# Delta heads of a two-layer trunk: where the next head's projection, the v convolution and the first q tap run

## What was changed

- Tiles 0 and 1 of the next head's k panel (16 of the 48 chunks of k and q) are made after the z panel, ahead of the turns, in banks 6 and 7, and ScalarE copies them to `raw_k` at once. 3 of the other 32 chunks go ahead of the second direction's values, and 29 stay in the tail, with a new `FILL`.
- The v convolution goes from the second direction's slots to the first's, with `kd[0]` as its output.
- ScalarE makes the first of the q taps, and sets `inv[0]` at the head of the first direction's substitution; VectorE did both.
- q is copied by tile instead of in one piece; the k convolution in the tail starts one step earlier.
- On TensorE, sums and transposes at the start of a head stand one half tile or one tile later; the transposes of v, the weights and the values behind the slots are put in another order.
- Buffers: `raw_k` is kept over the slots, so the slots' `xl`, the second state buffers and `part[0]` share a new `by_head`, and `rep[0]` moves by one buffer.

```diff
-    FILL = [4] * 6 + [3] * 4 + [2] * 6
+    FILL = [3] + [2] * 11 + [1] * 4
...
             eng.wait_ge(rep_full[d], 16 * h + 16)
-            eng.tensor_tensor(inv[:], unit, unit, ALU.mult).then_inc(sub_step[d], 1)
+            if d == 1:
+                eng.tensor_tensor(inv[:], unit_of(), unit_of(), ALU.mult).then_inc(sub_step[d], 1)
...
 TensorE, start of a head
+                pe.wait_ge(q_read, 3 * h + 2)
+                tile(2, 1, 0, KC // 2)
                 if not first:
                     pe.wait_ge(post_act, 2 * h - 1)
                     sums(6, dn.osq).then_inc(post_full, 1)
-                tile(2, 1, 0, KC // 2)
...
                 sums(7, dn.kd[0]).then_inc(l2_full, 1)
+                tile(3, 1)
                 if not first:
                     pe.wait_ge(post_step, 2 * h)
                 nine(1, dn.kn, None, True).then_inc(grp_full, 1)
-                tile(3, 1)
+                tile(3, 2)
                 pe.wait_ge(recip, 2 * h + 2)
                 read(READ_KTR)
                 spread(dn.kd[0]).then_inc(l2_full, 1)
-                tile(3, 2)
+                if more:
+                    pe.wait_ge(s.split_low.sem, 4 * h + (p0 + 5))
+                    buf = p0 % 2
+                    for t in range(2):
+                        for k in range(KC):
+                            mm = three_products(pe, psum[:, 6 + t, 0:TW], ...)
+                        mm.then_inc(grp_full, 1)
...
                 def turn_of(d, g):
                     pe.wait_ge(tt_init, 2 * h + (d + 1))
+                    if use < 2 and more:
+                        read((READ_K0, READ_K1)[use])
...
 TensorE, behind the slots
+                weights_of(0)
                 pe.wait_ge(t_upd, 2 * SLOTS * h + 2 * SLOTS)
                 nine(1, lambda n: blk(dn.kn, n), lambda n: blk(dn.qn, n)).then_inc(grp_full, 1)
+                weights_of(1)
+                read(READ_QK)
+                values_of(0)
                 read(READ_W1)
+                if more:
+                    ahead(4 * h + (p0 + 4), 2 * KC, 2 * KC + 3, h + 2)
+                pe.wait_ge(ub_ready, 2 * h + 1)
+                values_of(1)
+                fill(0)
...
 ScalarE
+                act.wait_ge(decay_act, 4 * h + 2)
+                act.activation(dn.qn[:], dn.raw["q"][:], ACT.Copy, scale=at_head(dn.conv, 0, h, 2)
+                               ).then_inc(conv_step["q"], 1)
                 if not first:
-                    act.wait_ge(decay_act, 4 * h + 2)
                     square_o(h)
...
+                act.activation(dn.inv[0][:], unit_of(), ACT.Copy).then_inc(sub_step[0], 1)
...
+                if more:
+                    for t in range(2):
+                        full((FULL_K0, FULL_K1)[t])
+                        evac_tile(dn.raw["k"], 6 + t, t).then_inc(grp_read, 1)
...
                 for c in range(SLOTS):
                     x_copy(1, c)
+                    if c == 1:
+                        act.wait_ge(conv_step["v"], 7 * h + 7)
+                        act.activation(dn.vf[:], dn.kd[0][:], ACT.Silu).then_inc(silu_done["v"], 1)
...
-                    if c == 7:
-                        silu("v", dn.vf, h + 1)
...
 VectorE
+            V_STEPS = {0: (0,), 1: (1,), 2: (2,), 3: (3,), 5: (4,), 6: (5,), 7: (6,)}
...
-                        if d == 1 and c < 7:
+                        if d == 0:
...
+                            for m in V_STEPS.get(c, ()):
+                                conv("v", dn.kd[0], h + 1, h, m)
...
-                k_steps = {3: (0,), 4: (1, 2), 5: (3, 4), 6: (5, 6)}
+                k_steps = {2: (0,), 3: (1, 2), 4: (3, 4), 5: (5, 6)}
```

More of the change, by code:

```diff
@@ L1516, in __init__ @@
         sb = s.placer("dn", s.x_at, s.rest + 75584)
-        raw_k, t0 = sb("raw_k", [P, T]), sb("t0", [P, T])
+        raw_k = sb("raw_k", [P, T])
+        t0, tt0 = sb("t0", [P, T]), sb("tt0", [P, T])
         self.raw = {"k": raw_k} | {n: sb(f"raw_{n}", [P, T]) for n in "qv"}
@@ L1529, in __init__ @@
         self.kd = [kd0, self.k_tok]
-        tt0, self.osum = sb("tt0", [P, T]), sb("osum", [P, T])
+        self.osum = sb("osum", [P, T])
         self.t, self.tt = [t0, self.v_tok], [tt0, self.osum]
-        self.xl = [raw_k[:, i * TW:(i + 1) * TW] for i in range(2)]
+        self.by_head = sb("by_head", [P, 2 * P + NT * BASE])
+        self.xl = [raw_k[:, 2 * TW:3 * TW], self.by_head[:, 0:TW]]
         self.bm = [sb(f"bm{i}", [P, TW])[:] for i in range(2)]
@@ L1537, in __init__ @@
         self.rep = [s.at(f"dn_rep{d}", [P, BASE, NT, BASE], F32, at)
-                    for d, at in enumerate((s.x_at, s.x_at + 4 * T * 14))]
+                    for d, at in enumerate((s.x_at + 4 * T, s.x_at + 4 * T * 15))]
         self.osq = self.v_tok
@@ L1552, in __init__ @@
         self.inv = [sb(f"inverse{d}", [P, NT, BASE]) for d in range(2)]
-        self.part = [sb(f"part{d}", [P, NT, BASE]) for d in range(2)]
-        self.state = [[sb(f"state{d}{i}", [P, P]) for i in range(2)] for d in range(2)]
+        self.part = [self.by_head[:, 2 * P:2 * P + NT * BASE].rearrange("p (n c) -> p n c", c=BASE),
+                     sb("part1", [P, NT, BASE])[:]]
+        self.state = [[sb(f"state{d}", [P, P])[:], self.by_head[:, d * P:(d + 1) * P]] for d in range(2)]
         self.conv = sb("conv", [P, 24, 4])
@@ L1738, in delta_stage, with full_count, read_count @@
     nc, psum, I, p0 = s.nc, s.psum, s.I, s.p0
-    FULL_KK, FULL_KTR, FULL_VTR, FULL_QK, FULL_W0, FULL_W1 = range(1, 7)
-    READ_KK, READ_V, READ_L2Q, READ_KTR, READ_Z, READ_VTR, READ_QK, READ_W0, READ_W1 = range(1, 10)
-    FULLS, READS = FULL_W1, READ_W1
-    FILL = [4] * 6 + [3] * 4 + [2] * 6
+    (FULL_KK, FULL_KTR, FULL_K0, FULL_K1, FULL_VTR, FULL_W0, FULL_QK, FULL_W1, FULL_Q0, FULL_Q1) = range(1, 11)
+    (READ_KK, READ_V, READ_L2Q, READ_KTR, READ_Z, READ_K0, READ_K1, READ_VTR, READ_W0, READ_QK, READ_W1
+     ) = range(1, 12)
+    FULLS, READS = FULL_Q1, READ_W1
+    def full_count(h, n, more):
+        return FULLS * h + (n if more or n < FULL_K0 else n - 2)
+    def read_count(h, n, more):
+        return READS * h + (n if more or n < READ_K0 else n - 2)
+    FILL = [3] + [2] * 11 + [1] * 4
     with ExitStack() as ctx:
@@ L1795, in at_head, with unit_of @@
             return t[:, ds(h + part * DN_H, 1), j:j + 1].rearrange("p a b -> p (a b)")
+        def unit_of():
+            return dn.unit[:].rearrange("p (o c) -> p o c", o=1).to_broadcast([P, NT, BASE])
         def substitute(eng, d, h):
@@ L1801, in substitute @@
             rep, inv, part = dn.rep[d], dn.inv[d], dn.part[d]
-            unit = dn.unit[:].rearrange("p (o c) -> p o c", o=1).to_broadcast([P, NT, BASE])
-            eng.tensor_tensor(inv[:], unit, unit, ALU.mult).then_inc(sub_step[d], 1)
+            if d == 1:
+                eng.tensor_tensor(inv[:], unit_of(), unit_of(), ALU.mult).then_inc(sub_step[d], 1)
             for i in range(BASE - 1):
@@ L1859, in body @@
                 for d in range(2):
-                    sp.dma_start(dn.state[d][0][:], I["state_delta"][d, ds(h, 1)].rearrange("a p n -> p (a n)")
+                    sp.dma_start(dn.state[d][0], I["state_delta"][d, ds(h, 1)].rearrange("a p n -> p (a n)")
                                  ).then_inc(s_loaded, 16)
@@ L1865, in body @@
                     for r in range(2):
-                        sp.dma_start(copies[r], dn.part[d][:].rearrange("p n c -> p (n c)")).then_inc(a_out[d], 16)
+                        sp.dma_start(copies[r], dn.part[d].rearrange("p n c -> p (n c)")).then_inc(a_out[d], 16)
                     sp.wait_ge(a_out[d], 32 * h + 32)
@@ L1936, in kd @@
                 def kd(d):
-                    if d == 1:
+                    if d == 0:
+                        pool.wait_ge(silu_done["v"], h + 1)
+                    else:
                         pool.wait_ge(kg_ready, 2 * h + 2)
@@ L1943, in decayed @@
                 def decayed():
-                    pool.wait_ge(grp_read, READS * h + READ_QK)
+                    pool.wait_ge(grp_read, read_count(h, READ_QK, more))
                     mul(dn.pt[1][:], dn.pt[1][:], dn.qk[:]).then_inc(pt_ready[1], 1)
@@ L1975, in body @@
                     masked(0, c)
+                split(h, 4)
                 if not first:
@@ L1980, in body @@
                     masked(0, c)
-                split(h, 4)
                 for c in range(SLOTS):
@@ L1987, in body @@
                         decayed_q(1)
-                    if c == 5:
+                    if c == 6:
                         kd(0)
@@ L2038, in ahead @@
                         pe.wait_ge(s.split_low.sem, p + (j + 1))
-                    if m == 24:
+                    if m == (24 if k_reads == 1 else 40):
                         pe.wait_ge(k_read, k_reads)
@@ L2045, in ahead @@
                         mm.then_inc(s.panel_used.sem, 1)
+                    elif m in (31, 39) and k_reads > 1:
+                        mm.then_inc(grp_full, 1)
             ahead(p0, 0, 48, 1)
@@ L2064, in read @@
```

(115 more changed lines are left out.)

## What the kernel has to compute

```python
def odd_mixer(h, w_in, conv_w, a_log, dt_bias, o_norm, w_out, s0):
    qkv, z, ab = jnp.split(h @ w_in, [DN_QKV, DN_QKV + DN_HV], axis=-1)
    qkv = jax.nn.silu(centred_conv(qkv, conv_w)).astype(jnp.float32)     # 4 taps per channel
    q, k, v = jnp.split(qkv, [DN_HK, 2 * DN_HK], axis=-1)
    q = l2norm(q.reshape(B, T, DN_HEADS, DN_DK)) * (DN_DK ** -0.5)
    k = l2norm(k.reshape(B, T, DN_HEADS, DN_DK))
    ...
    o_f, s_f = chunk_gated_delta(q, k, v, g[:, :, 0], beta[:, :, 0], s0[:, 0])   # forward
    o_b, s_b = chunk_gated_delta(q[:, ::-1], ...)                                # backward
    o = rmsnorm(o_f + o_b[:, ::-1], o_norm) * jax.nn.silu(z...)
```

## The kernel as it stood

| | before |
|---|---|
| median time of 3 runs | 3774.64 us |
| profiled execution: time / span | 3779.03 us / 3777.3 us |
| granted TensorE clock, mean | 0.949 |
| TensorE busy (matmul) | 3345.6 us (89%) |
| VectorE busy | 1943.7 us (51%) |
| ScalarE busy | 1030.9 us (27%) |
| GpSimd busy | 1125.7 us (30%) |

### Its profile

The page is one execution under the profiler, slowest core; times in us unless marked ns, Lnnn a source line. Parts: engine busy times, 40 slices in busy tenths (PEclk is TensorE's granted clock), DMA queues, the critical chain, the costliest instruction groups (busy, mean ns, idle before and its releaser), DMA issues. The chain is left out here.

```text
span 3777.3 us, 51814 instructions
## 1 busy us (share of the span) xinstructions
PE 3345.6 (89%) x20310; PEld 3189.6 (84%) x20310; DVE 1943.7 (51%) x2759; ACT 1030.9 (27%) x1573; POOL 1125.7 (30%) x797
## 2 busy tenths in 40 slices
PE   4984699899999999689889889889888999999996
PEld 2972589799999999578788778789787999999995
DVE  8757653643443344855665764765746122132217
ACT  3226340311111111343433433533523111111110
POOL 2213001321212112244544644644533211221121
PEclk7997799999999999889999999999998999999998
DMA  4520101212111221131231221221320111111111
GB/s 164 183 100 8 58 1 45 84 68 83 63 68 62 72 80 67 68 79 32 68 72 31 66 67 38 66 64 41 99 84 24 45 46 40 45 40 45 40 45 67
DMA packets 103577, 237.92 MB, mean 63 GB/s; under 512 B 8108, under 2 KB 61132, under 8 KB 100428
## 3 DMA queue, kind: packets, MB, share of 16 engines
q1 hardware_dynamic: 103372, 234.82, 19.9%
HBM read 217.54 MB, written 17.26 MB: 62 GB/s over the span
## 5 line engine op out<-in xcount | busy, mean ns | idle before, releaser
L55 PE MATMUL psum<-h_high,panel_high 128*128 128x384 f32 x3624 | 1246.0, 344 | 112.8 <-DVE h_low L495 78.2
L56 PE MATMUL psum<-h_low,panel_high 128*128 128x384 f32 x3624 | 1224.3, 338 | 0.0
L57 PE MATMUL psum<-h_high,panel_low 128*128 128x384 f32 x3624 | 1223.6, 338 | 0.0
L187 POOL TENSOR_TENSOR panel_low<-panel_raw,panel_high 128x1024 fp32r<-128x1024 f32 x196 | 488.0, 2490 | 1722.8 <-ACT panel_high L182 1678.3
L55 PEld LDWEIGHTS psum<-h_high,panel_high 128*128 128x128 f32 x3624 | 690.7, 191 | 154.4 <-issue 95.0
L56 PEld LDWEIGHTS psum<-h_low,panel_high 128*128 128x128 f32 x3624 | 691.5, 191 | 0.0
L57 PEld LDWEIGHTS psum<-h_high,panel_low 128*128 128x128 f32 x3624 | 690.2, 190 | 0.0
L847 DVE TENSOR_TENSOR ffn_product<-ffn_silu_gate,psum 128x1152 f32<-128x1152 f32 x44 | 59.6, 1354 | 712.0 <-PE psum L57 710.6
L182 ACT ACTIVATE panel_high<-panel_raw 128x1024 fp32r<-128x1024 f32 x195 | 205.2, 1052 | 628.8 <-PE psum L57 560.4
L55 PE MATMUL psum<-ffn_mid_high,panel_high 128*128 128x384 f32 x1056 | 354.3, 336 | 15.7 <-DVE x L650 10.1
L57 PE MATMUL psum<-ffn_mid_high,panel_low 128*128 128x384 f32 x1056 | 352.9, 334 | 0.0
(11 more groups left out here) (320 smaller groups left out, 4721.3 us busy)
## 6 DMA issues: line engine op xcount, KB each, us to landing
panel_raw<-in_stream SPq DMA_DIRECT2D x197, 512.0 KB, 3.3
ffn_mod_panels<-in_wmod SPq DMA_DIRECT2D x24, 1024.0 KB, 7.2
dn_rep<-blocks_spill SPq DMA_DIRECT2D x16, 1152.0 KB, 7.7
in_mod_panels<-in_wmod SPq DMA_DIRECT2D x16, 1024.0 KB, 5.3
dn_qg<-rows_spill SPq DMA_DIRECT2D x16, 576.0 KB, 15.4
first_mod_panels<-in_wmod SPq DMA_DIRECT2D x8, 1024.0 KB, 13.9
x<-in_x SPq DMA_DIRECT2D x3, 1536.0 KB, 14.3
x<-in_x SPq DMA_DIRECT2D x1, 4608.0 KB, 16.9
```

Of the source, the lines that this page charges most:

```text
L55: pe.matmul(out, wh, xh, start=first, stop=False)
L56: pe.matmul(out, wh, xl, start=False, stop=False)
L57: return pe.matmul(out, wl, xh, start=False, stop=last)
L187: pool.tensor_tensor(self.wl[buf][:], self.raw[buf][:], self.wh[buf][:].bitcast(F32), ALU.subtract).then_inc(self.split_low.sem, 1)
```

## Forecast, written ahead of the run

The prediction took TensorE to bound the delta heads, with gains only from its waits: 33 + 17 + 20 - 8 = 62 us, so 3713 us, range 3680 to 3748.

## Measured

The kernel now needs 0.93% less time.

The changed kernel takes 3740.39 us (median of 4 runs, 3735.31 to 3743.52) against 3775.27 us before in the same comparison: the ratio is 0.9907, with a 95% interval of 0.989 to 0.9924. The gain is 35 us, a little over half of the 62 us forecast; the time lies inside the range given.

A forecast was written before the change was run, and what follows sets the result against it.

The forecast's parts named there:

- The chunks run in the wait, and the tail gets shorter by as much: Before the turns: 16 chunks, 8.3 us, cover TensorE's 4.5 us wait per head; with the earlier inverse, 33 of 35.9 us gained.
- VectorE's list, from a head's first reciprocal to the inverse, gets some 5 us shorter: Up to the inverse, VectorE loses the first q tap, 2.92 us, and setting the inverse, 2.63 us; inverse some 5 us earlier.
- 17 us from the transposes behind the output's norm: Transposes behind the output's norm wait 17.8 us; one more tile ahead, 8 chunks or 4.2 us, gains 17 us.
- 20 us from smaller waits: Smaller TensorE waits at the head's borders and behind the slots: 20 us gained together, an estimate.
- The second direction's turns would keep their wait: At the second direction's turns, TensorE's wait of 12.4 us stays.
- The slots' copies would keep theirs, 15.8 us: In the slots, the wait for copies, 15.8 us, stays, since the v activation only changes its slot.
- 8 us for the v convolution beside GpSimd and a thinner tail: First direction's slots and half-filled tail: VectorE's v convolution beside GpSimd and steps waiting for VectorE cost about 1 us a head.
- The way to a slower kernel, 1 us lost in each slot and each step of the tail: First direction's slots and tail's 8 steps: 17 us a head lost against 9 gained, about 3835 us; slower by over 0.2%: 0.06.

## Looking back

### Why the time came out as it did

The gain of 35 us comes from 16 chunks of the next head's k (a chunk is three matmul products, 0.52 us) that now stand ahead of the turns, the transposes with which TensorE takes up the first direction's inverse: with them put back in the tail, and the rest of the change kept, the kernel took 3770.55 us instead of 3740.39. They run while TensorE would wait for VectorE's inverse, 12.8 us a head without them; the tail they left is 5 us shorter. The rest of the change is worth 3.4 us.

- **The chunks run in the wait, and the tail gets shorter by as much: right in kind, while both sizes were off.** The forecast put 33 us on it, less 8 us: 25 us. The wait to be filled turned out 12.8 us a head and not 4.5, so all 8.3 us of chunks were free in 7 heads, 58 us; the tail gave back 27.8 us of it in a new wait for new values; and taking the chunks back cost 30 us. That the wait itself would go was wrong: it was 35.9 us over all heads before and is 42.4 after.
- **VectorE's list, from a head's first reciprocal to the inverse, gets some 5 us shorter: wrong, and this is the step that failed.** In the head measured it went from 42.9 to 47.1 us, and in the last head, which has no chunks, TensorE's wait for the inverse grew from 3.5 to 12.9 us. The 2.63 us read for setting the inverse was no work but a stand behind a GpSimd operation, which the next short operation took over; the 2.92 us of the first q tap was for the most part such a stand too, as a tap of the same shape takes 0.81 us beside an idle GpSimd, and the taps left grew from 6.3 to 8.1 us. The change also moved a second GpSimd operation of 2.39 us there, a gap of 2.05 us, spent waiting for TensorE, came in before k's norm, and the later steps of the substitution, some of them beside GpSimd's own, took 1.75 us longer. With tap and setting back on VectorE, the kernel took 3737.96 us, the same. With the two GpSimd operations cut to 128 columns, the list was 40.3 us and the kernel took 3670.79 us.
- **17 us from the transposes behind the output's norm: wrong to add. 20 us from smaller waits: they came, and the list took them back.** The first did shrink, from 17.8 to 4.4 us. But it lies ahead of the turns, and what TensorE saves there it waits for at the turns, as VectorE's list ends later. The others lie mostly behind the turns: with the chunks back in the tail, slots, stretch behind them and border are 59.9 us in the head measured against 64.2 before, a real gain of 4.3 us, and the list's growth of 4.2 us took as much. So 37 us were forecast here, and all parts but the chunks make 3.4 us.
- **The second direction's turns would keep their wait: right** (12.4 and 12.6 us). **The slots' copies would keep theirs, 15.8 us: wrong.** It left the list. In the kernel before, ScalarE stood 2.66 us at the v activation for VectorE's last v tap, with the next slot's copy behind it; with the taps in the first direction's slots they are done by then.
- **8 us for the v convolution beside GpSimd and a thinner tail: the term was too small,** as the wait for new values in the tail is 27.8 us. Earlier k taps run beside GpSimd's exponents, 3.4 to 3.8 us a pair in the head measured against 1.5 to 2.2 us where those exponents alone were cut to 8 of 128 columns; there the wait fell to 0.2 us and the kernel took 3697.4 us, with the same thin filling.
- **The way to a slower kernel, 1 us lost in each slot and each step of the tail, did not come:** the slots got 1.2 us shorter in the head measured, and the tail's new wait is 4.0 us a head. (17 us lost against 9 gained in each of 8 heads would be some 3839 us, not 3835.)

The miss of 27 us is thus these 37 us, of which 3.4 came; the chunks with the tail's new wait gave 30 us where 25 were forecast. That the time fell inside the range is in part luck: the longer list that cost the other gains also made the wait longer that the chunks fill.

### What to carry to other kernels

When one engine waits for another at a fixed point, sum the waits ahead of that point once, by the list that ends last there, and not one by one; work moved into such a wait is free up to its length. Before a short operation is taken off a busy engine, look at what runs beside it: where it ends together with a GpSimd operation that began ahead of it, its time is a wait that the next one inherits. A TensorE wait of some us costs more than its length if the granted clock behind it is low.

### What the runs showed of the hardware

VectorE operations with two inputs in SBUF stand still behind a GpSimd operation that began before them, however short they are: 2.47 us for one that takes 0.34 us when GpSimd's operation is short. A tap that reads one whole tensor and its constants took 2.92 us beside GpSimd and 0.81 us without. It holds in the other direction too: GpSimd's 128x81 subtraction took 1.37 us as VectorE's 1.39 us spread of the inverse had begun 0.25 us ahead of it (2098.17 us), where such a step takes about 0.4 us. Operations with one input in PSUM kept their 0.59 to 0.61 us. The Trainium skill says so on its page SBUF — State Buffer, section "SBUF: two separate sides": VectorE with two SBUF inputs and a GpSimd operation that reads SBUF share an exclusive lock for a whole instruction, and the one that comes second fully blocks. The trace agrees, in both directions.

After 3.5 us in which TensorE ran nothing, its granted clock was 0.50 for the next 3.5 us, and back at 1.00 from 2106.7 us. The Trainium skill's page TensorE: Matmul & The Clock Gate, "Part 1: The HAM clock gate", names these two levels, 1.2 GHz for an idle array and 2.4 GHz for a busy one; this trace agrees, with 0.50 behind the wait and 1.00 in the dense work after it.
